# Conditioning blocks of an adaLN backbone step: weights stationary, two conditioning columns moving

### Which function is being tuned?

```python
def ada_modulation(cond, w, b):              # cond (1024), w (1024, 6144), b (6144)
    m = jax.nn.silu(cond) @ w + b
    return jnp.split(m, 6, axis=-1)

# context tokens with c_ctx, latent tokens with c, same weights
sh1, sc1, g1, sh2, sc2, g2 = ada_modulation(c_ctx, w_ada[l], b_ada[l])
h = rms_norm(xp, norm1_g[l]) * (1.0 + sc1) + sh1
q, k, v, u_pool, u_conv = input_projection(h, w_in[l])
...  # attention, pooling, convolution, output projection (x g1), top-2 MoE (x g2)
```

### What does the change do?

The weights become the stationary operand, 32 columns at a time, and the two conditioning columns move. Four column groups take the four quarters of 128 output channels, so the result lies with the channels on partitions and two columns for each 128 channels; ScalarE copies those 8 columns straight into `mod`. The transposes, the copy into `adr`, the padding of `cond` and its clearing, and the two warming matmuls beside each of the transposes of blocks 10 and 11 go away. A block has 128 matmuls instead of 32.

```diff
-    cond = sb("cond", [P, KD, 32])
+    cond = sb("cond", [P, KD, 2])
 ...
         def ada(j):                                   # ScalarE
-            if j:
-                filled(act, "adT", {2: 0, 1: 2, 3: 1}.get(j, j - 1))
             b = filled(act, "ada", j)
-            evac(adr[:, :], b[:, 0:P])
-
-        def adT(j):
-            b = filled(act, "adT", j)
-            evac(mod[:, j // 2, :, 4 * (j % 2):4 * (j % 2) + 4],
-                 b[:, 0:P].rearrange("p (q s) -> p s q", q=4)[:, 0:2, :])
+            evac(mod[:, j // 2, :, 4 * (j % 2):4 * (j % 2) + 4], b[:, 0:8].rearrange("p (q s) -> p s q", q=4))
 ...
             b = take("ada", j)                        # TensorE
-            for k in range(KD):
-                for q in range(4):
-                    ins = mm(b[32 * q:32 * q + 32, 0:P], cond[:, k, :], w[:, k, q * P:(q + 1) * P],
-                             start=k == 0, stop=k == KD - 1)
+            for m in range(4):
+                for k in range(KD):
+                    for q in range(4):
+                        o = m * P + 32 * q
+                        ins = mm(b[32 * q:32 * q + 32, 2 * m:2 * m + 2], w[:, k, o:o + 32], cond[:, k, :],
+                                 start=k == 0, stop=k == KD - 1)
             give(ins)
 ...
-        def adT(j):
-            emptied(pe, "ada", j)
-            b = take("adT", j)
-            give(nc.tensor.transpose(b[:, 0:P], adr[:, :], ident))
 ...
         for j in (10, 11):
             ada(j)
-            keep_warm(2)
-            adT(j)
 ...
-        g.memset(cond[:, :, :], 0.0).then_inc(S["cond_zero"], 1)
-            emptied(pool, "adT", 2 * vec + (a + n) // 4 - 1)
+            emptied(pool, "ada", 2 * vec + (a + n) // 4 - 1)
```

More of the change, by code:

```diff
@@ L142, in fill_plan @@
     turned = [(("xT", i, h), "AD"[h]) for i in range(TT) for h in range(2)]
[L143 to L146, removed]
+    plan += turned[0:6] + [(("ada", 0), "A")] + turned[6:] + [(("ada", 2), "A"), (("cw",), "D")]
+    plan += [(("ada", 1), "A"), (("ada", 3), "A")]
     plan += [(("pa", m), "A") for m in range(4)] + [(("pac",), "A"), (("ada", 4), "A")]
-    plan += [(("g", m), "A") for m in range(2)] + [(("gc",), "A"), (("adT", 4), "A"), (("ada", 5), "A")]
-    plan += [(("q", m), "A") for m in range(4)] + [(("qc",), "A"), (("adT", 5), "A"), (("ada", 6), "A")]
+    plan += [(("g", m), "A") for m in range(2)] + [(("gc",), "A"), (("ada", 5), "A")]
+    plan += [(("q", m), "A") for m in range(4)] + [(("qc",), "A"), (("ada", 6), "A")]
     plan += [(("ck", i), "A") for i in range(2)]
-    plan += [(("k", m), "A") for m in range(4)] + [(("kc",), "A"), (("adT", 6), "A"), (("ada", 7), "A")]
+    plan += [(("k", m), "A") for m in range(4)] + [(("kc",), "A"), (("ada", 7), "A")]
     plan += [(("mu",), "D"), (("muc",), "D")]
     plan += [(("v", m), "A") for m in range(2)] + [(("var",), "D"), (("varc",), "D")]
-    plan += [(("v", m), "A") for m in range(2, 4)] + [(("vc",), "A"), (("adT", 7), "A"), (("ada", 8), "A")]
-    plan += [(("ko",), "A"), (("pl", 0), "A"), (("pl", 1), "A"), (("plc",), "A"), (("adT", 8), "A")]
+    plan += [(("v", m), "A") for m in range(2, 4)] + [(("vc",), "A"), (("ada", 8), "A")]
+    plan += [(("ko",), "A"), (("pl", 0), "A"), (("pl", 1), "A"), (("plc",), "A")]
     for j in range(STEPS):
@@ L172, in fill_plan @@
             plan += [(("lgT", i - TT), "A"), (("lg", i - TT), "A")]
-    for j in (10, 11):
-        plan += [(("ada", j), "A"), (("adT", j), "A")]
+    plan += [(("ada", 10), "A"), (("ada", 11), "A")]
     plan += [(("rank",), "D"), (("first", 0), "D"), (("first", 1), "D"), (("table",), "D"), (("gateT",), "A")]
@@ L181 @@
 STEPS = PAIRS + 3
-BESIDE = {0: [("pw", 0)], 1: [("pw", 1)], 2: [("pwc",)], 3: [("ada", 9)], 4: [("adT", 9)], 15: [("modT",)],
+BESIDE = {0: [("pw", 0)], 1: [("pw", 1)], 2: [("pwc",)], 3: [("ada", 9)], 15: [("modT",)],
           PAIRS + 1: [("Sc", 0), ("Sc", 1)], PAIRS + 2: [("wo", 0, 0)]}
@@ L188 @@
 NTH = {key: n for n, (key, _) in enumerate(PLAN)}
-ASIDE = {("table",): 5, ("gateT",): 4, ("ada", 1): 6, ("adT", 1): 7, ("ada", 3): 6, ("adT", 3): 7}
+ASIDE = {("table",): 5, ("gateT",): 4, ("ada", 1): 6, ("ada", 3): 7}
 ASIDE.update({("S", u): u % 4 for u in range(2 * PAIRS)})
@@ L320, in build @@
     S = {n: sem(n) for n in """cst_in rest_in w3_in vec_in cw_in small_in poolw_in cachek_in cachev_in rpb_in rpad_out rwin_out raw_in bc_in bc2_in
-        psum_full evac_a evac_d cond_zero cond_ready ssq_ready ms_ready sqrt_ready xn_ready mod_ready h_ready h0_ready
+        psum_full evac_a evac_d cond_ready ssq_ready ms_ready sqrt_ready xn_ready mod_ready h_ready h0_ready
         pads_ready rpad_ready ones_ready tap_done df_ready sq_ready sd_ready yn_ready
@@ L614, in _ @@
         emptied(act, "vec")
-        act.wait_ge(S["cond_zero"], 1)
         sc.activation(cond[:, :, 0], V("c_ctx"), ACT.Silu)
@@ L642, in _ @@
         xT(4)
-        adT(0)
         for j in (2, 1, 3):
             ada(j)
-            adT(j)
         act.wait_ge(S["pads_ready"], 2)
@@ L662, in _ @@
         evac(sg[:, :, NLAT:NTOK], b[:, 0:256].rearrange("p (m n) -> p m n", m=2), ACT.Sigmoid)
-        adT(4)
         ada(5)
@@ L669, in _ @@
         evac(qT[:, :, NLAT:NTOK], b[:, :].rearrange("p (m n) -> p m n", m=4), scale=DH ** -0.5)
-        adT(5)
         ada(6)
@@ L682, in _ @@
         evac(kpT[:, :, :], b[:, :].rearrange("p (m n) -> p m n", m=4))
-        adT(6)
         ada(7)
@@ L707, in _ @@
         evac(vp[:, :, 0:DH], b[:, :].rearrange("p (h e) -> p h e", h=H))
-        adT(7)
         ada(8)
@@ L719, in _ @@
                  scale=V("pool_scale")[:, m:m + 1])
-        adT(8)
         def pw(m):
@@ L734, in modT @@
             evac(mrow, b[0:48, 0:P])
-        beside = {"pw": pw, "pwc": pwc, "ada": ada, "adT": adT, "modT": modT}
+        beside = {"pw": pw, "pwc": pwc, "ada": ada, "modT": modT}
         def aT(i):
@@ L1561, in _ @@
                 ada(0)
-        adT(0)
         ada(2)
-        adT(2)
         pe.wait_ge(S["cw_in"], 16 * (len(VR2) + 1))
@@ L1593, in _ @@
         emptied(pe, "cw")
-        emptied(pe, "adT", 2)
+        emptied(pe, "ada", 2)
         def begin(k, ms):
@@ L1605, in _ @@
         begin(2, range(4))
-        adT(1)
         ada(3)
-        begin(3, range(2))
-        adT(3)
-        begin(3, range(2, 4))
+        begin(3, range(4))
         project(3, "pa", "pac", begun=4)
@@ L1706, in project_out @@
             give(ins)
-        beside = {"pw": pw, "pwc": pwc, "ada": ada, "adT": adT, "modT": modT, "Sc": prompt_scores, "wo": project_out}
+        beside = {"pw": pw, "pwc": pwc, "ada": ada, "modT": modT, "Sc": prompt_scores, "wo": project_out}
         def aT(i):
```

### What did one profiled run look like?

How to read it: one execution, slowest core, us unless ns; L and a number is a source line. 1 busy time by engine, 2 the same in 40 slices (tenths; PEclk the granted TensorE clock), 3 DMA queues, 4 the chain that set the end, 5 groups by cost and what they waited for, 6 DMA issues and landing times.

```text
span 712.0 us, 11891 instructions
## 1 busy us (share of the span) xinstructions
PE 675.1 (95%) x4927; PEld 398.6 (56%) x4927; DVE 243.4 (34%) x524; ACT 149.8 (21%) x326; POOL 151.5 (21%) x183
## 2 busy tenths in 40 slices
PE   3899999999999999999879999999999999999985
PEld 3557546565447775544575546566546654665432
DVE  5310099900225873332475211110111011101196
ACT  6112100111156771121301111101101110111032
POOL 5127930900033631213010300000100010001500
PEclk9999999999999999999989999999999999999998
DMA  9994760608967003390693899979999999999713
GB/s 327 388 326 73 235 233 1 237 0 345 300 243 302 10 1 120 133 339 29 220 372 118 284 374 382 392 267 418 391 385 399 417 378 382 391 420 360 251 74 142
DMA packets 50855, 186.17 MB, mean 261 GB/s; under 512 B 7200, under 2 KB 9785, under 8 KB 46576
## 3 DMA queue, kind: packets, MB, share of 16 engines
q1 hardware_dynamic: 43568, 163.18, 61.1%
q0 software_dynamic: 7120, 22.17, 9.3%
q10 hardware_dynamic: 112, 0.04, 0.0%
HBM read 163.13 MB, written 22.31 MB: 260 GB/s over the span
## 4 chain that ended last, share of the span: by engine, by line
PE 88%; DMA 5%; DVE 3%; issue 1%; ACT 1%; SPq 0%; POOL 0%; DVEq 0%; ACTq 0%
PE bank L1871 12%; PE bank L1580 12%; PE bank L1878 10%; PE bank L1704 10%; PE bank L1903 5%; PE bank L1894 5%; PE bank L1643 5%; DMA slots<-in_w_ada 4%; PE bank L1585 4%; PE bank L1523 3%; PE bank L1886 3%; PE bank L1541 3%; PE bank L1738 2%; PE bank L1858 2%; PE bank L1911 2%; PE bank L2037 1%
## 5 line engine op out<-in xcount | busy, mean ns | idle before, releaser
L1580 PE MATMUL bank<-ra,slots 128*128 128x512 f32 x192 | 83.3, 594 | 0.4 <-DVE ra L918 0.4
L1871 PE MATMUL bank<-rb,rc 128*128 128x512 f32 x160 | 70.2, 595 | 0.0
L1704 PE MATMUL bank<-slots,rc 128*128 128x512 f32 x160 | 69.9, 593 | 0.0
L1254 DVE TENSOR_TENSOR rc<-re,bank 128x256 f32<-128x256 f32 (+1 forms) x32 | 10.2, 359 | 160.8 <-PE bank L1878 88.4
L1580 PEld LDWEIGHTS bank<-ra,slots 128*128 128x128 f32 x192 | 36.1, 190 | 45.6 <-issue 44.6
L1463 POOL COPY gi<-ridx 128x1 uint32<-128x1 uint32 x16 | 2.9, 184 | 248.7 <-PE bank L1858 223.3
L581 ACT ACTIVATE rb<-bank 128x512 f32<-128x512 f32 (+1 forms) x64 | 30.3, 524 | 109.5 <-PE bank L1580 49.7
L933 DVE SCALAR_TENSOR_TENSOR re<-re,cwT 128x670 f32<-128x670 f32 x60 | 52.3, 948 | 0.0
L1871 PEld LDWEIGHTS bank<-rb,rc 128*128 128x128 f32 x160 | 30.0, 190 | 37.3 <-issue 37.2
L1878 PE MATMUL bank<-slots,rc 128*64 128x256 f32 x448 | 50.6, 381 | 0.0
L1704 PEld LDWEIGHTS bank<-slots,rc 128*128 128x128 f32 x160 | 29.9, 190 | 34.9 <-issue 34.9
(11 more groups left out here) (322 smaller groups left out, 960.9 us busy)
## 6 DMA issues: line engine op xcount, KB each, us to landing
slots<-in_w_ada SPq DMA_DIRECT2D x10, 2048.0 KB, 12.6
slots<-in_moe_w_gate SPq DMA_DIRECT2D x8, 2048.0 KB, 12.5
rb<-in_moe_w_gate SPq DMA_DIRECT2D x8, 2048.0 KB, 11.8
slots<-in_moe_w_up SPq DMA_DIRECT2D x8, 2048.0 KB, 13.5
slots<-in_moe_w_down SPq DMA_DIRECT2D x8, 2048.0 KB, 13.8
rb<-in_moe_w_up SPq DMA_DIRECT2D x8, 2048.0 KB, 13.1
rb<-in_moe_w_down SPq DMA_DIRECT2D x8, 2048.0 KB, 11.3
scratch_yd<-rb SPq DMA_DIRECT2D x1, 7680.0 KB, 21.2
```

Source lines behind the costliest of these rows:

```text
L1580: ins = mm(b[:, :], w[:, k, m * P:(m + 1) * P], hT[:, k, 0:NLAT], start=k == 0, stop=k == KD - 1)
L1704: ins = mm(b[:, :], mT[:, k, i * P:(i + 1) * P], wo[k // 4][:, k % 4, 512 * hf:512 * hf + 512], start=k == 4, stop=k == 3)
L1871: ins = mm(bank[2 + q][:, :], rows[:, k, :], w[:, k, :], start=k == 0, stop=k == KD - 1)
```

### How fast was the old version?

| what | before |
|---|---|
| median of the runs | 714.11 us |
| profiled execution's span | 712.0 us |
| TensorE matmul busy | 675.1 us (95%), 4927 instructions |
| TensorE weight load busy | 398.6 us (56%) |
| VectorE / ScalarE / GpSimd busy | 243.4 / 149.8 / 151.5 us |
| the chain that ended last | 88% TensorE, 5% DMA |
| conditioning matmuls on that chain (L1541) | 3% of the span |
| TensorE idle before them until their weights landed, blocks 0 to 9 | 3.1 us in all |

### Did it help?

Slower: a run takes 10.1% more time than it did.

The changed kernel takes 787.14 us (median of 4 runs, 783.88 to 788.21) against 714.25 us before: 1.1006 times as long, 95% interval 1.098 to 1.1032. That is 73 us slower; the profiled execution's span grew by 74.4 us, from 712.0 to 786.4 us.

A forecast was written before the change was run, and what follows sets the result against it. The prediction took TensorE as the bound, busy for 95% of the span. From 714.25 us, +60 us for blocks and some -8 us removed made 766 us; 25 to 45 us for the clock led to 798 us, range 757 to 822.

The forecast's parts named there:

- The direction: Whole kernel: slower by over 0.2% at 96%, faster by over 0.2% at 3%, within 0.2% at 1%.
- The ground: Whole kernel: TensorE busy for 95% of the span, eleven of twelve conditioning blocks on the chain, so block length enters the total.
- +60 us: Twelve conditioning blocks on TensorE: each grows from 1.89 to 6.9 us, 5.0 us more, through its weight loads.
- 256 x 27 = 6.9 us: One conditioning block: 256 instructions, each with a load of 32 stationary columns that occupies TensorE for 27 ns.
- The step that failed: Conditioning blocks: each small load occupies TensorE for 27 ns, so a block's 256 loads add up to 6.9 us.
- 0.83 ns a column: Weight loads on TensorE: 32 columns take 110 ns and 128 take 190, so 80 / 96 = 0.83 ns for a column.
- The row that was to bear the step out: Stationary 128 x 128 with two moving columns: 1.26 us for 10, no quicker than its loads.
- the way to the other side: Conditioning blocks: four column groups load at once, a block takes at most 1.5 us, kernel 707 us; faster by over 0.2%: 3%.
- The clock term: Block tails and dense work behind: two-column matmuls halve the clock to 1.2 GHz, costing 2 to 4 us a block, 25 to 45 in all.
- What came off: Twelve transposes of 0.11 us, two warming groups of 0.64 us, evacuation waits and about 3 us of opening weight waits: some -8 us.

### Why the prediction held, and which steps of it did not

**The main cause of the loss** is that TensorE ran out of instructions. The change turns a conditioning block of 64 TensorE matmul instructions into one of 256, each with its own weight load, and these are consumed at 9 ns each, a piece of the instruction stream (16 KB, 128 matmul instructions with their loads) in 1.2 us, while at eleven of thirteen stops the next piece came 4.9 to 6.7 us after the piece before it had begun to run. At every stop a packet of the instruction queue landed 1.2 to 1.6 us before TensorE went on. In the twelve blocks TensorE stood idle for 51.2 us, against 3.2 us before. With half the matmuls of each block left out, a block, then one piece long, took 1.18 us with no stop in ten of the twelve; with five blocks' matmuls spread among wide ones, the same instructions and the same loads, the kernel took 770.0 us instead of 787.1; with 64 stationary columns, half the instructions and the same weights, 753.8 us.

**The direction and the range** (757 to 822 us, forecast 798) held, with 787.14 us. The ground was right: eleven of twelve blocks are on the chain, so what a block loses is lost in the total. With the change made in four, five and two of the blocks alone the kernel lost 17.6, 38.8 and 11.8 us. That the sum came so near is in its largest term luck: +60 us were forecast for the blocks as time in which the engine loads weights, and 59.6 us came, 11.6 of them busy and 48 idle.

**That a block takes 256 x 27 = 6.9 us, each load of 32 columns holding the engine for 27 ns,** was right as a number and wrong as a mechanism. The blocks took 35.4 + 51.2 us, 7.2 us each, but only 2.95 us of a block is work, 2.31 us in the one that met no stop, and 4.3 us is standing still. The step that failed took the load of 32 columns as 27 ns that nothing else could share. Loads of different column groups run at the same time: 9.2 ns a matmul instruction with four groups, 29.9 with two, which by the prediction's own estimate of 0.83 ns a column is about 27 / 4 and 54 / 2 plus two or three nanoseconds. The row that was to bear the step out, ten matmul instructions with 128 stationary and two moving columns in 1.26 us in the kernel before, did not bear on it, since such a load fills all groups. And the way to the other side that the prediction named, "the loads of the four column groups run at the same time ... 707 us", had its condition met and not its outcome: the block was free to run in about 2.3 us (1.5 us was named) and its instructions were not there. The prediction had no term for the supply of instructions at all, though the page of the profile gives the count of every engine and the packets of the instruction queue.

**The clock term**, 25 to 45 us, was right in kind and near in size. Outside of the conditioning blocks TensorE is busy for 706.0 - 35.4 = 670.6 us, against 675.1 - 23.8 = 651.3 before: 19.3 us more for less work, since twelve transposes and four warming matmuls are gone. With 128 columns moved by each small matmul, the same instructions and a granted clock of 0.992 over the span instead of 0.933, this rest was busy for 649.7 us, so the low clock costs 20.9 us there. In the blocks it is some 8 us more, by an estimate from the one block that ran at the full clock throughout (35.4 - 12 x 2.31 us). Where the stops were absent, the same block form with 2 and with 64 moving columns took 753.8 and 731.9 us, so there the low clock cost 22 us. With 128 stationary columns the granted clock went from 1.00 to 0.50 in the middle of a block in which the engine never stood idle, so the two-column matmuls are enough for it. In the changed kernel the two come together, and how much of its fall hangs on the stops stays open: moving 32 or 64 columns left the clock at 0.95 to 0.96 of the span, and moving 128 held it at 0.992 but changed the block's length as well.

**What came off**, some 8 us in the prediction for transposes, warming matmuls and waits, can be read as the rest: idle time grew by 80.4 - 36.9 = 43.5 us in all while the blocks' own grew by 48, so 4.5 us of other waits went; the busy time grew by 30.9 us, 11.6 in the blocks and 19.3 outside. 43.5 + 30.9 is the 74.4 us between the two spans.

The Trainium skill (Runtime: NRT & Kernel Launch, Instruction fetch mechanics) says that the sequencer fetches its stream in blocks of 16 KiB, 256 instructions, through a DMA queue of its own, one page ahead. This case's trace agrees: 18 more packets of 16,384 bytes for 4531 more instructions. The same section says that the fetch is hidden, because instructions are dispatched more slowly than they arrive. Here the measurement differs and decides: 51.2 us of stops.

### What carries over to other kernels?

Count instructions, not only columns and bytes. A stretch that runs through a piece of the instruction stream (here 128 matmul instructions with their loads) in much less than the 5 to 6.7 us that the next one took here is likely to stop for it: make the tiles larger, or put such work among long instructions, whose time lets the stream catch up. And when a matmul moves only a few columns, look at the granted clock behind it, since the wide work that follows may pay for it; repeating the columns can win that back, as it did by 22 us here with 64 stationary columns. With 32 stationary columns, where the engine stops, it gained nothing that is clear of noise: 782.7, 787.1 and 795.2 us with 32, 64 and 128 columns moved, against 787.1. An operand that is "nearly free" to move does not make a matmul nearly free: before turning a product round, compare the instructions that each way needs.

### What was not expected of the hardware?

- Small loads into four column groups overlap: 128 matmul instructions with 32 stationary and 2 moving columns in 1.18 us, 9.2 ns each. The Trainium skill (TensorE: Matmul & The Clock Gate, Part 1) has start-to-start never below about 25 ns for one small matmul after another; in four column groups these rows go well below it.
- How long a stop lasts seems to hang on what else the DMA engines do. At 203 to 210 us, with 344 to 414 GB/s of other traffic from 204 us on, the next piece came 6.1 us after the one before it had begun; in the attention, with the engines idle, it came after 3.5 us, and the stop was 2.29 us (windows on TensorE: stretch; us, busy (count), granted clock, DMA share, GB/s):

```profile
279.00:280.00 1.00, 1.00 (x140) 1.00 0.00 0
280.00:281.00 1.00, 0.21 (x24) 1.00 0.06 16
281.00:282.00 1.00, 0.00 (x0) 1.00 0.00 0
```

  The packet itself takes about 1 us in either case; it starts 3.7 us after the piece before it began in the first, 1.2 us after in the second. At the one other stop whose wait began with idle engines, the first of the last block, the piece came after 3.9 us, and at the eleven with traffic after 4.9 to 6.7 us. That the traffic is the cause was not tried by itself.
- The same wide matmul, put between small ones, takes 1.05 us instead of 0.87.
